# x rows of tiles 0 to 7 kept in SBUF from the first norm to the residual, in the places of the gate and up blocks 2 and 3

## What was changed

Eight new names `xe0` to `xe7` of 4096 bytes are laid over `wg3` (tiles 0, 1), `wu3` (2, 3), `wg2` (4, 5) and `wu2` (6, 7). x of tiles 0 to 7 is loaded there once, serves the first norm, is the residual's operand and takes the x1 row in place; it is still stored to memory for the feed-forward's residual. The second load of these tiles goes. The second norm of tiles 0 to 2 reads `xe` where it read `xn[0]`, so the three x1 loads go too, and stands one or two steps earlier. Loads of blocks 0 and 1 are issued at steps 6 and 13, block 2 at step 24 behind the stores of tiles 4 to 7, block 3 at step 28 behind those of tiles 0 to 3 and the scaled row of tile 2.

```diff
+    xe = [nc.alloc_sbuf_tensor_at("xe%d" % t, [128, 1024], F32, offset=16512 + (24576, 24576 + 32768, 16384, 16384 + 32768)[t // 2] + 4096 * (t % 2)) for t in range(8)]
...
-    SQ2_AT, HB2_AT, TR2_AT = {24: 0, 26: 1, 28: 2}, {25: 0, 27: 1, 29: 2}, {26: 0, 28: 1, 30: 2}
+    SQ2_AT, HB2_AT, TR2_AT = {23: 0, 25: 1, 26: 2}, {24: 0, 26: 1, 27: 2}, {25: 0, 27: 1, 28: 2}
...
-    X1_SP = (0, 1, 2, 4, 5)
+    X1_SP = (4, 5)
...
+        def x_rows(t):
+            return xe[t] if t < 8 else xn[t % 3]
+        def x1_rows(t):
+            return xe[t] if t < 8 else xr[t % 2]
+        def x1_stored(t):
+            return (st_xe[t], 16) if t < 8 else (st_x1[t % 2], 16 * ((t - 8) // 2 + 1))
...
             def row_squares(kind, t):
                 if kind == "n1":
-                    src = xn[t % 3]
-                    act.wait_ge(ld_xn[t % 3], 16 * (t // 3 + 1))
+                    src = x_rows(t)
+                    act.wait_ge(*((ld_xe[t], 16) if t < 8 else (ld_xn[t % 3], 16 * ((t - 8) // 3 + 1))))
+                elif t < 3:
+                    src = xe[t]
+                    act.wait_ge(d_x1, 2 * (t + 1))
...
             def mix_residual(t):
-                dve.wait_ge(ld_xr[t % 2], 16 * (t // 2 + 1))
+                if t >= 8:
+                    dve.wait_ge(ld_xr[t % 2], 16 * ((t - 8) // 2 + 1))
...
-                if n in (4, 8, 12, 16):
-                    load_gate_up(n // 4 - 1)
+                if n in (6, 13):
+                    load_gate_up((n - 6) // 7)
+                if n == 24:
+                    for t in range(4, 8):
+                        pool.wait_ge(*x1_stored(t))
+                    load_gate_up(2)
+                if n == 28:
+                    for t in range(4):
+                        pool.wait_ge(*x1_stored(t))
+                    pool.wait_ge(*hb_done(19))
+                    load_gate_up(3)
...
             def xn_load(t):
-                if t >= 3:
-                    sp.wait_ge(*hb_done(t - 3))
+                if t >= 7:
+                    sp.wait_ge(*hb_done(t - 3 if t >= 11 else t - 5))
...
-            xr_load(0)
             sp.dma_start(out=gb[:], in_=bass.AP(tensor=g_mix_post.tensor, offset=0, ap=[[0, 128], [1, 1024]])).then_inc(ld_gb[0], 16)
             sp.wait_ge(d_wpl, 1)
-            xr_load(1)
             for t in range(7, 27):
...
-                if t == 20:
-                    x1_load(1)
-                if t == 21:
-                    x1_load(2)
                 if 0 <= t - 10 <= 16:
                     x1_store(t - 10)
-                if t == 18:
-                    x1_load(0)
-                if 2 <= t - 8 <= 16:
+                if t in (14, 15):
+                    xr_load(t - 6)
+                if 10 <= t - 8 <= 16:
                     xr_load(t - 8)
```

More of the change, by code:

```diff
@@ L366, in build_program @@
         ld_wd = [sem("ld_wd%d" % i) for i in range(3)]
+        ld_xe = [sem("ld_xe%d" % t) for t in range(8)]; st_xe = [sem("st_xe%d" % t) for t in range(8)]
         ld_xn = [sem("ld_xn%d" % i) for i in range(3)]
@@ L826, in norm_rows @@
                 c = stat(kind, t)
-                src = xn[t % 3] if kind == "n1" else xn[0]
+                src = x_rows(t) if kind == "n1" else xe[t]
                 act.wait_ge(g_rs[kind], t + 1)
@@ L1118, in first_rows @@
                 c = stat("n1", t)
-                dve.tensor_scalar(out=hb[t % 2][:], in0=xn[t % 3][:], scalar1=stats[:, c + 4:c + 5], scalar2=None, op0=ALU.mult).then_inc(d_hb, 1)
+                dve.tensor_scalar(out=hb[t % 2][:], in0=xe[t][:], scalar1=stats[:, c + 4:c + 5], scalar2=None, op0=ALU.mult).then_inc(d_hb, 1)
             def mix_scale(t):
@@ L1138, in mix_residual @@
                     dve.wait_ge(d_pn, 2 * t + hf + 1)
-                    dve.scalar_tensor_tensor(out=xr[t % 2][0:rows, hs], in0=PF[P.bank(("mp", t, hf))][0:rows, :], scalar=stats[0:rows, c + 4:c + 5],
-                                             in1=xr[t % 2][0:rows, hs], op0=ALU.mult, op1=ALU.add).then_inc(d_x1, 1)
+                    dve.scalar_tensor_tensor(out=x1_rows(t)[0:rows, hs], in0=PF[P.bank(("mp", t, hf))][0:rows, :], scalar=stats[0:rows, c + 4:c + 5],
+                                             in1=x1_rows(t)[0:rows, hs], op0=ALU.mult, op1=ALU.add).then_inc(d_x1, 1)
             def u_copy(s, z):
@@ L1470, in norm_rows @@
                 c = stat(kind, t)
-                src = xn[t % 3] if kind == "n1" else xn[0]
+                src = xn[0]
                 rstd(kind, t)
@@ L1568, in xn_load @@
             def xn_load(t):
[L1569 to L1570 removed]
+                if t >= 7:
+                    sp.wait_ge(*hb_done(t - 3 if t >= 11 else t - 5))
                 src = x_p[t * 128:(t + 1) * 128, :] if t < 16 else x_s[:, :]
[L1572 removed]
+                sp.dma_start(out=x_rows(t)[0:rows_of(t), :], in_=src).then_inc(ld_xe[t] if t < 8 else ld_xn[t % 3], 16)
             def xr_load(t):
[L1575 to L1576 removed]
+                if t >= 10:
+                    sp.wait_ge(*x1_stored(t - 2))
                 src = x_p[t * 128:(t + 1) * 128, :] if t < 16 else x_s[:, :]
@@ L1581, in x1_store @@
                 sp.wait_ge(d_x1, 2 * (t + 1))
-                sp.dma_start(out=sc_x[t, 0:rows_of(t), :], in_=xr[t % 2][0:rows_of(t), :]).then_inc(st_x1[t % 2], 16)
+                sp.dma_start(out=sc_x[t, 0:rows_of(t), :], in_=x1_rows(t)[0:rows_of(t), :]).then_inc(*((st_xe[t], 16) if t < 8 else (st_x1[t % 2], 16)))
             def x1_load(t):
-                sp.wait_ge(*hb_done(16 + t if t > 0 else 15))
-                sp.wait_ge(st_x1[t % 2], 16 * (t // 2 + 1))
+                sp.wait_ge(*hb_done(16 + t))
+                sp.wait_ge(*x1_stored(t))
                 sp.dma_start(out=xn[0][0:rows_of(t), :], in_=sc_x[t, 0:rows_of(t), :]).then_inc(ld_x1, 16)
```

10 lines of the change are left out of this document (6 added, 4 removed).

## The program it belongs to

```python
h = rmsnorm(x, g_mix_pre)
q, k, v, u = split(h @ w_in)                  # 512 | 128 | 128 | 512
a = sliding_window_attention(q, k, v)         # chunks of 64 rows, window 128
m = multiscale_pool(u) @ w_pool * pool_scale
x = x + rmsnorm(concat(a, m) @ w_out, g_mix_post)
h = rmsnorm(x, g_ffn_pre)
f = (silu(h @ w_ffn_gate) * (h @ w_ffn_up)) @ w_ffn_down
x = x + rmsnorm(f, g_ffn_post)
y = x + sigmoid(x @ w_ple_gate) * (p @ w_ple)
```

## Where the time went without the edit

| what | value |
|---|---|
| median of 3 runs | 816.42 us (816.13 to 817.04) |
| the profiled execution | 818.43 us |
| its span on the slowest core (core 4) | 816.6 us |
| spans of the 8 cores | 807.3 to 816.6 us |
| PE busy | 766.3 us (94%) |
| DVE, ACT, POOL busy | 343.6, 288.2, 211.7 us |
| bytes moved by DMA | 89.54 MB |
| x loads for the residual (`xr<-x_p`) | 16 of 512 KB, median 6.0 us to landing |

### Its profile

One profiled execution on the slowest core, in us unless ns is written; L12 is line 12 of the kernel. 1 busy time (PEld: TensorE's weight loads), 2 busy tenths in 40 slices (PEclk: granted clock), 3 DMA queues, 4 the chain that ended last, 5 costly groups with the idle time before them and its releaser, 6 DMA issues.

```text
span 816.6 us, 12922 instructions; the slowest of 8 cores (807.3 to 816.6 us)
## 1 busy us (share of the span) xinstructions
PE 766.3 (94%) x4972; PEld 462.1 (57%) x5020; DVE 343.6 (42%) x750; ACT 288.2 (35%) x736; POOL 211.7 (26%) x278
## 2 busy tenths in 40 slices
PE   2789999899899999999999999999999999999997
PEld 1567777565555554555545555455554775466643
DVE  3383777776765431513224223322323333332125
ACT  1374778677552231223312222122311232222133
POOL 1274777556631122300320003200120003200010
PEclk9787999999999999999999999999999999999999
DMA  8999699944259798922440223202340035222001
GB/s 158 179 211 200 126 215 234 199 136 146 100 125 192 170 163 199 172 49 81 126 108 16 71 71 105 68 17 71 80 124 0 18 97 127 46 64 56 1 2 64
DMA packets 71182, 89.54 MB, mean 110 GB/s; under 512 B 36488, under 2 KB 52746, under 8 KB 71121
## 3 DMA queue, kind: packets, MB, share of 16 engines
q0 software_dynamic: 22800, 32.02, 24.9%
q1 hardware_dynamic: 47313, 56.04, 23.4%
q10 hardware_dynamic: 1008, 0.65, 0.4%
HBM read 89.01 MB, written 17.66 MB: 131 GB/s over the span
## 4 chain that ended last, share of the span: by engine, by line
PE 67%; DMA 2%; DVE 2%; issue 1%; POOL 1%; ACT 1%; SPq 0%; ACTq 0%; DVEq 0%; POOLq 0%
PE PS L612 19%; PE PS L589 17%; PE PS L596 17%; PE PS L687 6%; PE PS L571 2%; PE PS L677 1%; DMA pT<-pbf 1%; DMA y_p<-xn 1%; DMA xn<-sc_x 1%; POOL hb L1476 0%; DVE PS L1293 0%; ACT sig_x L980 0%; PE PS L661 0%; DVE xn L1297 0%; PE PS L532 0%
## 5 line engine op out<-in xcount | busy, mean ns | idle before, releaser
L589 PE MATMUL PS<-hT,wg 128*128 128x384 bf16 (+2 forms) x1056 | 179.2, 313 | 3.0 <-ACT sg L914 2.4
L596 PE MATMUL PS<-hT,wu 128*128 128x384 bf16 (+2 forms) x1056 | 179.1, 313 | 0.8 <-DVE actT L1247 0.8
L589 PEld LDWEIGHTS PS<-hT,wg 128*128 128x128 bf16 x1056 | 102.2, 98 | 60.5 <-ACT sg L914 3.2
L596 PEld LDWEIGHTS PS<-hT,wu 128*128 128x128 bf16 x1056 | 103.2, 98 | 55.2 <-DVE actT L1247 1.0
L1247 DVE TENSOR_TENSOR actT<-PS,sg 128x384 bf16<-128x384 f32 (+2 forms) x116 | 60.2, 519 | 153.8 <-PE PS L596 142.6
L914 ACT ACTIVATE sg<-PS 128x384 f32<-128x384 f32 (+2 forms) x116 | 53.1, 458 | 147.4 <-PE PS L589 116.6
L438 PE MATMUL PS<-hT,wA 128*128 128x256 bf16 (+1 forms) x576 | 77.7, 293 | 3.8 <-DMA wA<-w_in 3.8
L1420 POOL TENSOR_SCALAR stats<-stats 128x1 f32<-128x1 f32 (+1 forms) x50 | 12.5, 251 | 241.8 <-ACT hb L820 104.6
L1464 POOL TENSOR_TENSOR Pn<-Sb,stats 128x768 bf16<-128x768 f32 (+3 forms) x36 | 47.3, 1315 | 83.6 <-DVE stats L1206 77.9
L438 PEld LDWEIGHTS PS<-hT,wA 128*128 128x128 bf16 x576 | 59.1, 104 | 15.7 <-issue 4.2
L892 ACT ACTIVATE Sb<-Sb,stats 128x193 f32<-128x193 f32 (+3 forms) x132 | 57.6, 444 | 21.6 <-DVE stats L1192 20.6
(11 more groups left out here) (170 smaller groups left out, 944.7 us busy)
## 6 DMA issues: line engine op xcount, KB each, us to landing
xn<-x_p SPq DMA_DIRECT2D x16, 512.0 KB, 7.0
xr<-x_p SPq DMA_DIRECT2D x16, 512.0 KB, 6.0
sc_x<-xr SPq DMA_DIRECT2D x16, 512.0 KB, 7.4
xn<-sc_x SPq DMA_DIRECT2D x16, 512.0 KB, 4.0
xn<-sc_x POOLq DMA_DIRECT2D x11, 512.0 KB, 4.6
y_p<-xn SPq DMA_DIRECT2D x11, 512.0 KB, 2.6
wg<-w_gate POOLq DMA_DIRECT2D x4, 1024.0 KB, 17.6
wu<-w_up POOLq DMA_DIRECT2D x4, 1024.0 KB, 23.8
```

Source lines behind the costliest of these rows:

```text
L589: m = pe.matmul(PF[gbank][:, 0:n], wg[blk][:, k, cc:cc + 128], hT2[:, k, 0:n], start=(k == 0), stop=(k == 7))
L596: m = pe.matmul(PF[ubank][:, 0:n], wu[blk][:, k, cc:cc + 128], hT2[:, k, 0:n], start=(k == 0), stop=(k == 7))
```

## Measured

Run time stayed within half a per cent, down by 0.46%.

In the first comparison the changed kernel takes 813.86 us (median) where the kernel before takes 817.09 in the same comparison and 816.42 in the runs shown first. The ratio is 0.9954, 95% interval 0.9936 to 0.9973: 2.2 to 5.2 us faster. Both agree with a gain of about 3 us; the second alone would also allow almost nothing. Executions that a disturbance of one die had lengthened are left out of all ratios, and of the medians of the experiments.

The account below looks back on a forecast made before the run. It took the first 300 us as bound by PE except at named stalls. Core 6, slowest after the change, went from 815.9 less 2.4 to 813.5; the program gains 3.1 from median 816.42: 813.3 us, all cases 810.2 to 816.2.

Parts of the forecast that it names:

- Part 1, the x stall: Residual's x load of tile 6, about 154 us: stall goes whole, worth 3.6, 2.3 and 0 us on cores 4, 1, 6.
- Part 2, steps 23 to 27: Second norm moved earlier: 1.24 us wait at step 26 goes, 1.21 scaling on DVE joins step 27; taken as 0.
- the 2.5 that the last part of the prediction named as its sign: Sign of being right: PE's wait for the pooling copy near 207 us has grown to about 2.5.
- Part 2, steps 28 to 30: Moved squares, copy, transposes and scaling free 0.48 + 0.8 + 0.45 + 0.67 = 2.4 us on all cores.
- The 0.67 and the 0.45: First gate product's 0.67 us wait at 227.23 ends; eight transposes leaving step 30 are worth 0.45.
- the 1.12: PE's 1.12 us wait for the attention copy at 222.04: about 0.3 stays, 0.8 go.
- The 0.48 at 218.87: PE's 0.48 us wait at 218.87 goes because the squares leave step 28.
- Part 3, POOL and the DMA backlog: Weight-block issues moved on POOL: cost 0 with 1.5 us slack at step 28; DMA delay 3.6 against 6.6 slack.
- (a): Core 6's early lateness is luck of that execution; runs gain 4.7 to 6.0 us: 810.4 to 811.7; chance 0.14.
- (b): Almost no change: moved norm work loses 1.2 us on DVE in step 27, 1.2 gained: 815.2; chance 0.15.
- (c): Slower, down weights late: PE waits 5.9 us at about 322 us, 819.2; chance 0.08.
- (d): POOL held at step 28: two issues take 4 us more, PE loses 2.5: 815.8; chance 0.04.

Follow-up runs that it names:

- the second: The changed kernel, unaltered, timed again beside the kernel before on another chip: ratio 0.9972 (0.9945 to 0.9999).
- the thirty additions: Changed kernel with 30 small unread additions on POOL behind the issue of block 3 at step 28: ratio 1.0023 (0.9998 to 1.0047) to the kernel before.
- the eight additions: Changed kernel with eight small unread additions on POOL behind the issue of block 3 at step 28: ratio 0.9978 (0.9959 to 0.9996).
- the run with tile 1's transposes last: Changed kernel with tile 1's second-norm transposes and DVE scaling at the end of step 27 instead of its start: ratio 0.9973 (0.9950 to 0.9996).

## Review

### Why the prediction held, and where it missed

**Part 1, the x stall.** Right. It goes on every core: A to B 129.2 with no core above 129.3. Removing only the second load does the same, and moving only the blocks ends it too, so it was the two together, as the prediction put it. Its prices were right as well: PE waited 2.27 us on core 1 and 3.61 on core 4, and these waits are gone. From A to B those two cores gained more, 3.4 and 4.3 us, because the wait of step 26 (1.59 and 1.24) went too. On core 3 the stall was 2.0 us and about 1.6 of lost clock behind it. The prediction gave a loss of clock nothing, from the row of core 4. For that core it was right; the gain larger than the wait, which it weighed and set aside, is there on one core of the three. Core 6 gained 0.3, and leaving out the second load alone gave 1.4 on the mean core.

**Part 2, steps 23 to 27.** "PE's step ends where it did" is near the truth but not exact: cores without an x stall took 128.9 to 129.5 before (2, 5, 6, 7) and take 128.9 to 129.3 now. The wait of 1.24 went, the wait for DVE grew by 0.36 only and not to the 2.5 that the last part of the prediction named as its sign, and eight transposes (0.45) joined the stretch. So the value differs by core with the old wait at step 26: core 1, which had waited 1.59, gained 1.1 us beside its x stall, and core 5, which had waited 0.29, lost 0.3.

**Part 2, steps 28 to 30.** This is the term that was mis-sized: 2.4 us predicted, 1.6 measured (17.4 to 15.8 between B and C on cores without a fall of the clock). The 0.67 and the 0.45 came as said. Of the 1.12 remain 0.48 and not 0.3. The 0.48 at 218.87 did not go, because no square was in its way: it is what the copy takes between PE's product and PE's next need, and it stands in all these kernels with the same size. And the residual of 0.21 is new. 0.67 + 0.45 + 0.64 - 0.21 = 1.55.

**What no step had** is the granted clock between B and C. The prediction looked at it for the x stall only, found 1.00 on core 4 and gave it nothing. Four cores of the profile before lost 0.5 to 0.9 there, six of sixteen of the changed kernel 1.3 to 1.7. The rows ahead of the prediction are of core 4, which had no such fall. One core in eight paid it in the first profile and five in eight in the second, 0.2 and 1.0 us on the mean core, and that is why A to C gave 3.3 and then 2.5 us.

**Part 3, POOL and the DMA backlog.** Cost 0, right: the issues took 0.97 and 0.88 us and `Pn` followed without idle time. The slack of 1.5 for `Pn` was 1.7, as the thirty additions showed. But it was not the least one. The same POOL order carries the root that the residual needs, and that has 0.7 us; the eight additions and the run with tile 1's transposes last both ran into it. No long issue appeared, at 209 to 211 or elsewhere, so the factor that the prediction takes from the page SBUF — State Buffer of the Trainium skill is shown by no run here. The backlog was sized too large: 3.6 us of delay was reckoned, and the mean core's slack for the last down part went from 6.7 to 6.5 (core 4: 6.6 to 6.4; core 0, which lost most: 7.4 to 4.0). On core 0 block 3 landed at 229.7 and not at 243.4.

**The sum.** 813.3 predicted, 813.86 measured. Part of that agreement is luck, for the arithmetic is on the wrong cores. The prediction let core 6 be the slowest after the change, with 813.5; it had 807.0. Core 0 became the slowest because of waits far behind the change, between 300 and 800 us:

```profile
PE PS L603 <- DVE xn L1278: 2.9, 1, 2.9
PE PS L691 <- DMA pT<-pbf: 1.9, 1, 1.9
```

What carries over from run to run is the mean core's 2.5 to 3.3 us, and that is near the 3.1.

**The rivals.** (a) needs a gain from 4.7, (b) one of 1.2. The first comparison (2.2 to 5.2) leaves out (b) and holds the lower end of (a); the second (0.1 to 4.5) is the other way about. Neither is favoured. (c) and (d) did not happen; their mechanisms are real, and the profiles give the room that was left: at the least 4.0 us for the last down part, 11.1 for the second, 1.7 for POOL's normalisation and 0.7 for its root. What the prediction missed is a fifth case: that the x1 loads of tiles 0 to 2 could not have lived beside the moved blocks. It counted their removal as 1.24 us; without it the same block schedule loses 11.

### What to carry to other kernels

Before moving a bulk transfer, list the small transfers on other queues that come due while it runs, and give each the duration that such a one has beside a block: here 9 to 10 us. List every reader of an engine's work and not only the nearest one, for the least slack was on POOL's root and not on its normalisation. A change that removes small loads may be worth little by itself and be what makes the move of the large ones possible. And where PE has several waits of half a microsecond to two close together, read the granted clock of each core before and after, for what the clock loses behind them can be more than any one of them.

### What was not expected of the hardware

A load of 512 KB on SP beside a block of 2 MB took 8.7 and 10.2 us and a store 9.2; the median of all transfers into `xn` in the first of these programs is 4.9, the least 2.3. A wait of 3.6 us at 154 us in the kernel before left the granted clock at 1.00; a wait of 3.17 at 217 us, behind two shorter ones of 0.48 and 0.56, was followed by 0.50 (POOL held by thirty additions, core 2). And a wait of 2.0 at 151 us on core 3 of the kernel before was followed by 0.69, where 3.6 on core 4 and 2.3 on core 1 at the same place left 1.00. What told them apart was not tried. Eight additions on one column took POOL 0.15 us each back to back, where a power on one column takes 0.57.
